# An encoder layer's kernel on one core: products of chunks made once, attention's q and k in natural order

**Profile.** One profiled execution on the slowest core, in us unless ns is written; L12 is line 12 of the kernel. 1 busy time (PEld: TensorE's weight loads), 2 busy tenths in 40 slices (PEclk: granted clock), 3 DMA queues, 4 the chain that ended last, 5 costly groups with the idle time before them and its releaser, 6 DMA issues.

```text
span 1989.6 us, 27114 instructions
## 1 busy us (share of the span) xinstructions
PE 1947.4 (98%) x9089; PEld 1589.4 (80%) x9089; DVE 1384.3 (70%) x2791; ACT 889.3 (45%) x1422; POOL 222.0 (11%) x240
## 2 busy tenths in 40 slices
PE   8999999999999999999999999999999899999999
PEld 6888887888888888888887878787787677777787
DVE  7677868678768768767767575665666857667655
ACT  6554335344335435334453335545446463455222
POOL 0241000110110010010000111110110111111111
PEclk9999999999999999999999999999999899999999
DMA  6676543564564465365369864462655836347554
GB/s 210 218 272 229 190 160 113 139 151 126 134 162 119 108 159 148 107 159 148 115 206 369 208 154 92 116 175 50 169 121 131 263 75 191 99 119 209 104 117 106
DMA packets 159337, 310.37 MB, mean 156 GB/s; under 512 B 17072, under 2 KB 36048, under 8 KB 155488
## 3 DMA queue, kind: packets, MB, share of 16 engines
q1 hardware_dynamic: 128432, 247.81, 37.8%
q0 software_dynamic: 28608, 53.49, 17.3%
q10 hardware_dynamic: 2160, 7.34, 1.0%
HBM read 198.60 MB, written 118.37 MB: 159 GB/s over the span
## 4 chain that ended last, share of the span: by engine, by line
PE 84%; DMA 5%; DVE 5%; issue 4%; ACT 1%; SPq 0%; POOL 0%; DVEq 0%; ACTq 0%; POOLq 0%
PE ps L816 22%; PE ps L820 21%; PE ps L818 21%; PE ps L1019 3%; PE ps L988 2%; PE ps L1005 2%; DMA arena<-rot_dram 1%; PE ps L957 1%; PE ps L913 1%; PE ps L922 1%; PE ps L916 1%; PE ps L1023 1%; DMA rot_dram<-arena 1%; ACT w_hi L1056 1%; PE ps L1021 1%
## 5 line engine op out<-in xcount | busy, mean ns | idle before, releaser
L816 PE MATMUL ps<-t_hi,w_hi 128*128 128x512 f32 x2184 | 872.0, 399 | 24.4 <-issue 9.7
L820 PE MATMUL ps<-t_hi,w_lo 128*128 128x512 f32 x2184 | 853.5, 391 | 0.0
L818 PE MATMUL ps<-t_lo,w_hi 128*128 128x512 f32 x2184 | 853.2, 391 | 0.0
L816 PEld LDWEIGHTS ps<-t_hi,w_hi 128*128 128x128 f32 x2184 | 411.5, 188 | 125.3 <-issue 45.9
L820 PEld LDWEIGHTS ps<-t_hi,w_lo 128*128 128x128 f32 x2184 | 411.2, 188 | 87.7
L818 PEld LDWEIGHTS ps<-t_lo,w_hi 128*128 128x128 f32 x2184 | 412.1, 189 | 79.6
L1340 DVE TENSOR_TENSOR w_lo<-s_tmp,w_hi 128x512 fp32r<-128x512 f32 x312 | 221.5, 710 | 180.0 <-ACT w_hi L1056 169.2
L1056 ACT CAST w_hi<-s_tmp 128x512 fp32r<-128x512 f32 x312 | 193.9, 622 | 292.7 <-PE ps L820 273.2
L1340 DVE TENSOR_TENSOR w_lo<-w_raw,w_hi 128x512 fp32r<-128x512 f32 x234 | 165.4, 707 | 146.9 <-ACT w_hi L1056 140.6
L1056 ACT CAST w_hi<-w_raw 128x512 fp32r<-128x512 f32 x234 | 145.4, 621 | 225.4 <-PE ps L820 225.3
L413 POOL DMA_DIRECT2D fin_dram<-xt x32 | 28.1, 878 | 850.8 <-ACT xt L1069 829.7
(11 more groups left out here) (225 smaller groups left out, 2390.5 us busy)
## 6 DMA issues: line engine op xcount, KB each, us to landing
w_raw<-w_all_dram SPq DMA_DIRECT2D x320, 256.0 KB, 4.0
fin_dram<-xt SPq DMA_DIRECT2D x128, 256.0 KB, 4.3
fin_dram<-xt POOLq DMA_DIRECT2D x128, 256.0 KB, 5.0
arena<-fin_dram SPq DMA_DIRECT2D x64, 512.0 KB, 7.3
outT_dram<-xt POOLq DMA_DIRECT2D x60, 256.0 KB, 4.1
arena<-xT_dram SPq DMA_DIRECT2D x44, 256.0 KB, 6.0
arena<-xT_dram SPq DMA_DIRECT2D x16, 512.0 KB, 4.4
outT_dram<-xT_dram SPq DMA_DIRECT2D x16, 512.0 KB, 5.4
```

The lines of the kernel that those rows point to most:

```text
L816: nc.tensor.matmul(ps[:, bank, :], hi, t_hi[:, n, k, :], start=new and k == 0, stop=False, skip_group_check=True)
L818: nc.tensor.matmul(ps[:, bank, :], hi, t_lo[:, n, k, :], start=False, stop=False, skip_group_check=True)
L820: mm = nc.tensor.matmul(ps[:, bank, :], lo, t_hi[:, n, k, :], start=False, stop=k == KP - 1, skip_group_check=True)
```

**Timings so far.**

- time, median of 3 runs: 1998.57 us (1993.58 to 1999.31)
- time of the profiled execution: 1991.36 us
- its span: 1989.6 us
- TensorE matmul (PE) busy: 1947.4 us, 98%
- TensorE weight load (PEld) busy: 1589.4 us, 80%
- VectorE (DVE) busy: 1384.3 us, 70%
- ScalarE (ACT) busy: 889.3 us, 45%
- GpSimd (POOL) busy: 222.0 us, 11%
- chain that ended last: PE 84%, DMA 5%, DVE 5%, issue 4%, ACT 1%

**Task.**

```python
proj = einsum('bsd,df->bsf', rmsnorm(x, norm_w), w_in)    # split into q_a, k_a, v_a, z_a, q_m, k_m, v_m, ...
qa = rope_partial(rmsnorm(q_a, q_norm_w));  ka = rope_partial(rmsnorm(k_a, k_norm_w))
for window, dil in ((128, 1), (512, 4), (2048, 16)):
    o, lse = dilated_band_attention(qa, ka, va, dil, window // (2 * dil))
# the three are mixed by a softmax over lse, then multiplied by silu(z_a)

# mLSTM, chunk by chunk, forward and once more backward:
s = einsum('bhtd,bhsd->bhts', qc, kc) * w_intra
num = w_inter * einsum('bhtd,bhde->bhte', qc, C) + einsum('bhts,bhse->bhte', s, vc)
C_new = decay * C + einsum('bhs,bhsd,bhse->bhde', wk, kc, vc)

y = concatenate([attn, hm]);  out = x + einsum('bsf,fd->bsd', y, w_out)
```

**Patch.** In the mLSTM, k times q and the turned k are made for each of the 8 chunks in the forward walk, each chunk into its own columns of PSUM, and the backward walk reads them there. In attention, v is turned without being scaled, and the copy from PSUM multiplies by the norm of each token (kept as columns, which four small transfers bring from DRAM): four pieces on ScalarE in place of one copy, and two operations on VectorE as before. q and k stay in natural order of tokens; TensorE takes the classes with a step of four elements, and the 64 keys at the edge are now contiguous. The row norms keep natural order too on their way through DRAM.

```diff
+        v_cols, edge_cols = xq, epsx[0:CLASSES * EDGE, 0, 0:2]
...
+                if u == 58:
+                    sp.wait_ge(x_norm, 1)
+                    sp.dma_start(xrs_dram, xrs[0:1, :]).then_inc(xrs_out, 16)
+                if u == 100:
...
+                    for half in range(2):
+                        sp.dma_start(v_cols[:, 4 * half:4 * half + 4],
+                                     xrs_dram[0, half * HALF:(half + 1) * HALF].rearrange("(n r) -> n r", r=CLASSES)
+                                     ).then_inc(v_cols_in, 16)
+                        lo = HALF if half == 0 else HALF - CLASSES * EDGE
+                        sp.dma_start(edge_cols[:, half:half + 1], xrs_dram[0, lo:lo + CLASSES * EDGE].unsqueeze(1)
+                                     ).then_inc(v_cols_in, 16)
...
-                        sp.dma_start(rs_dram[h, i].rearrange("r b n -> b r n"),
-                                     qk_rs[i * TB:(i + 1) * TB].rearrange("p (r n) -> p r n", r=CLASSES)
-                                     ).then_inc(rs_out, 16)
+                        sp.dma_start(rs_dram[h, i], qk_rs[i * TB:(i + 1) * TB]).then_inc(rs_out, 16)
...
-            def step_inputs(j, n):
-                c, d = chunk_of(n), n // TB
+            def chunk_inputs(j, c):
+
                 cols = slice(c * P, (c + 1) * P)
-                if n == 0:
+                if c == 0:
                     pe.wait_ge(k_in, 16 * (j + 1))
                     pe.wait_ge(q_in, 16 * (j + 1))
+                    pe.wait_ge(m_v, 2 * j + 2)
                     if j == 0:
                         pe.wait_ge(g_dve, GD_COLS)
-                if 16 * j + n > 0:
-                    pe.wait_ge(m_ops, 16 * j + n)
-                    pe.wait_ge(m_kw, 16 * j + n)
-                nc.tensor.matmul(ps[:, 6, 2 * P:3 * P], kT[:, cols], qT[:, cols], start=True, stop=True)
-                nc.tensor.transpose(ps[:, 7, 0:P], kT[:, cols], ident[:]).then_inc(m_x, 1)
+                if 16 * j + c > 0:
+                    pe.wait_ge(m_ops, 16 * j + c)
+                    pe.wait_ge(m_kw, 16 * j + c)
+                nc.tensor.matmul(flat(6)[:, cols], kT[:, cols], qT[:, cols], start=True, stop=True)
+                nc.tensor.transpose(flat(2)[:, cols], kT[:, cols], ident[:]).then_inc(m_x, 1)
...
-                    if 0 <= n < STEPS:
-                        step_inputs(j, n)
+                    if 0 <= n < TB:
+                        chunk_inputs(j, n)
...
             def value_transposes(h):
-                pe.wait_ge(a_vs, h + 1)
+                pe.wait_ge(v_raw, 16 * (h + 1))
...
-                q = a_q[:, c * 256 + h * P:c * 256 + (h + 1) * P]
-                edge = P if h == 0 else P - EDGE
-                nc.tensor.matmul(ps[:, 4, :], q, by_class(a_k)[:, :, h * P:(h + 1) * P], start=True, stop=True)
-                nc.tensor.matmul(ps[:, 5, 0:CLASSES * EDGE], q,
-                                 by_class(a_k)[:, :, edge:edge + EDGE].rearrange("p r n -> p n r"),
+                q = to_class(a_q)[:, c, h * P:(h + 1) * P]
+                edge = HALF if h == 0 else HALF - CLASSES * EDGE
+                nc.tensor.matmul(ps[:, 4, :], q, to_class(a_k)[:, :, h * P:(h + 1) * P], start=True, stop=True)
+                nc.tensor.matmul(ps[:, 5, 0:CLASSES * EDGE], q, a_k[:, edge:edge + CLASSES * EDGE],
                                  start=True, stop=True)
-                nc.tensor.matmul(ps[:, 5, CLASSES * EDGE:MASK_B], q,
-                                 a_k[:, c * 256 + (1 - h) * P:c * 256 + (2 - h) * P], start=True, stop=True
-                                 ).then_inc(a_s, 1)
+                nc.tensor.matmul(ps[:, 5, CLASSES * EDGE:MASK_B], q, to_class(a_k)[:, c, (1 - h) * P:(2 - h) * P],
+                                 start=True, stop=True).then_inc(a_s, 1)
...
-                nc.scalar.activation(chunkbuf[:, i, 3, :], ps[:, 7, 0:P], ACT.Copy,
+                nc.scalar.activation(chunkbuf[:, i, 3, :], flat(2)[:, c * P:(c + 1) * P], ACT.Copy,
                                      scale=chunkbuf[:, i, 0, end:end + 1]).then_inc(m_kw, 1)
...
-                    nc.scalar.copy(vtok[:, 0:4, :], ps[:, 2, :].rearrange("p (b d) -> p b d", d=P)
-                                   ).then_inc(a_va, 1)
+                    act.wait_ge(v_cols_in, 64)
+                    for b in range(4):
+                        nc.scalar.activation(vtok[:, b, :], ps[:, 2, b * P:(b + 1) * P], ACT.Copy, scale=v_cols[:, b:b + 1]
+                                             ).then_inc(a_va, 1)
...
-                nc.vector.scalar_tensor_tensor(by_class(out), to_class(raw), w, by_class(out),
-                                               ALU.mult, ALU.mult).then_inc(a_rope, 1)
+                nc.vector.scalar_tensor_tensor(out, raw, w, out, ALU.mult, ALU.mult).then_inc(a_rope, 1)
...
-                if at == 10:
-                    dve.wait_ge(v_raw, 16 * (h + 1))
-                    nc.vector.tensor_tensor(v_at, v_at, xrs[:], ALU.mult).then_inc(a_vs, 1)
...
-                    nc.vector.tensor_copy(vtok[:, 4:8, :], ps[:, 3, :].rearrange("p (b d) -> p b d", d=P)
-                                          ).then_inc(a_vd, 1)
+                    dve.wait_ge(v_cols_in, 64)
+                    nc.vector.tensor_tensor(vtok[:, 4:8, :], ps[:, 3, :].rearrange("p (b d) -> p b d", d=P),
+                                            v_cols[:, 4:8].unsqueeze(2).to_broadcast([P, 4, P]), ALU.mult).then_inc(a_vd, 1)
```

More of the change, by code:

```diff
@@ L146, in prepared_in, with build_program @@
     return u + 2 if u + 2 < UNITS else None
-def build_program(nc, xT, w_all, w_gates, vecs, norm_cols, m_cols, att_mask, rope, eye, tri, fin, y_dram, t_dram, ty_dram, eps_dram, rows_dram, rs_dram,
+def build_program(nc, xT, w_all, w_gates, vecs, norm_cols, m_cols, att_mask, rope, eye, tri, fin, xrs_dram, y_dram, t_dram, ty_dram, eps_dram, rows_dram, rs_dram,
                   rot_dram, outT):
@@ L256, in build_program @@
         psS = ps[:, 4:6, :].rearrange("p b k -> p (b k)")
-        def by_class(row):
-            return row.rearrange("p (r n) -> p r n", r=CLASSES)
         def to_class(row):
@@ L303, in build_program @@
         x_norm = sem("x_norm")
+        xrs_out = sem("xrs_out")
+        v_cols_in = sem("v_cols_in")
         g_act = sem("g_act")
@@ L353, in build_program @@
         a_rope = sem("a_rope")
-        a_vs = sem("a_vs")
         a_zs = sem("a_zs")
@@ L498, in gate_stores @@
                     sp.dma_start(eps_dram, spread1[0:2 * TB, 0, :]).then_inc(rows_out, 16)
+                if u == 58:
+                    sp.wait_ge(x_norm, 1)
+                    sp.dma_start(xrs_dram, xrs[0:1, :]).then_inc(xrs_out, 16)
+                if u == 100:
+                    sp.wait_ge(xrs_out, 16)
+                    sp.wait_ge(x_cols, 7)
+                    sp.wait_ge(x_rms, 1)
+                    sp.wait_ge(x_pe, 2)
+                    for half in range(2):
[5 more added lines that the diff above has]
+                                     ).then_inc(v_cols_in, 16)
                 if u == 83:
@@ L561, in mlstm_loads @@
                     if j > 0:
-                        sp.wait_ge(m_x, 16 * j)
+                        sp.wait_ge(m_x, 8 * j)
                         sp.wait_ge(m_ops, 16 * j)
@@ L625, in attention_loads @@
                     sp.wait_ge(a_ss, h + 1)
-                    sp.dma_start((a_q, a_k)[i], rs_dram[h, i].rearrange("r b n -> (r b n)").unsqueeze(0)
+                    sp.dma_start((a_q, a_k)[i], rs_dram[h, i].rearrange("b n -> (b n)").unsqueeze(0)
                                  .to_broadcast([P, SEQ])).then_inc(bc_in[i], 16)
@@ L998, in prob_transposes @@
                 if i == 0:
-                    pe.wait_ge(a_va, g + 1)
+                    pe.wait_ge(a_va, 4 * g + 4)
                     pe.wait_ge(a_vd, 2 * g + 2)
@@ L1158, in m_step @@
                 act.wait_ge(m_w, 16 * j + n + 1)
-                act.wait_ge(m_x, 16 * j + n + 1)
+                act.wait_ge(m_x, 8 * j + c + 1)
                 end = 0 if d else P - 1
-                nc.scalar.activation(chunkbuf[:, i, 3, :], ps[:, 7, 0:P], ACT.Copy,
+                nc.scalar.activation(chunkbuf[:, i, 3, :], flat(2)[:, c * P:(c + 1) * P], ACT.Copy,
                                      scale=chunkbuf[:, i, 0, end:end + 1]).then_inc(m_kw, 1)
@@ L1611, in m_operands @@
                 nc.vector.tensor_copy(decay[:, i:i + 1], spread[i][:, 1, end:end + 1])
-                dve.wait_ge(m_x, 16 * j + n + 1)
+                dve.wait_ge(m_x, 8 * j + c + 1)
                 dve.wait_ge(m_w, 16 * j + n + 1)
-                nc.vector.tensor_tensor(chunkbuf[:, i, 1, :], ps[:, 6, 2 * P:3 * P], chunkbuf[:, i, 0, :], ALU.mult
+                nc.vector.tensor_tensor(chunkbuf[:, i, 1, :], flat(6)[:, c * P:(c + 1) * P], chunkbuf[:, i, 0, :], ALU.mult
                                         ).then_inc(m_ops, 1)
@@ L1775, in attention_dve @@
                         dve.wait_ge(rows_out, 96)
```

(21 more changed lines are left out.)

**Estimate beforehand.** The prediction took TensorE to bound the kernel, busy for 1947.4 of 1989.6 us. Its terms summed as 1998.6 - 10.6 + 2 - 1 = 1989.0 us, range 1980 to 2001 us.

**Outcome.** The kernel now needs 3.6% more time.

The change made the kernel slower: 2067.23 us in the median (2064.94 to 2068.51) against 1996.9 us (1993.58 to 1999.31), a ratio of 1.0356 with a 95% interval of 1.0341 to 1.0371.

What follows compares the result with a forecast made beforehand.

Steps and rivals of the forecast that it cites:

- The products of the recurrence made once: Recurrence: score matmul and k transposition made for 8 chunks instead of 16 steps, so 32 pairs of 0.33 us go, 10.6 us.
- Streamed k with a step of four is nearly free: Attention scores: streaming k with a step of four elements was taken as nearly free, judging by the edge matmul's 0.21 us.
- The rival course: Attention scores: a step of four makes streamed k cost twice, adding up to 64 us, or 2053 us; chance 13 in 100.
- The bound of 1.6 ns a column: Attention scores: most that streamed k could cost, from the edge matmul's 0.105 us a pass for 64 columns.
- q with a step of four: Attention scores: loading q with a step of four elements was allowed 2 us, since value transposes already take such an operand.
- VectorE relieved, TensorE barely waiting for it: Attention: cheaper normalising write and one pass over v less, but TensorE waited only 2.2 us for that write; net 1 us.

**Why the prediction was wrong.**

The forecast was 1989 us; 2067.23 us were measured against 1996.9. The main cause is that the score matmuls of attention stream k with a step of four float32 elements: one wide matmul of 128x512 took 1.79 us instead of 0.86, and with k taken side by side and all else of the change kept, the kernel took 1999.39 us, 67.8 us less. The profiles have 88 us more work in the scores, 8 us less waiting in attention and 10.5 us less in the recurrence, together about 70 us. The medians differ by 70.3 us, the two profiled executions by 73.6, of which some 3 us lie in the stages between and after these two.

- *The products of the recurrence made once: 32 pairs of 0.33 us, 10.6 us, all on TensorE's path.* Right. That part alone gave 1985.41 us against 1995.95, or 10.5 us, and in the whole change the stage went from 622.0 to 611.5 us.
- *Streamed k with a step of four is nearly free.* This step failed: the term was put at nothing. Its one hint was the old edge matmul: 64 columns that lie far apart, in two passes, took 0.21 us, as much as two passes of 128 plain columns. That is the price of twice the columns, and no reason was given for leaving it out. With the step, 0.89 us a pass of 512 columns was measured, 1.75 ns a column, against 0.43 us without. At that price 64 columns take 0.11 us, just what that row showed a pass. With q and k both side by side the same 64 columns took 0.17 us in two passes, 0.09 us each, so at so few columns a free step and a double price lie only about 0.02 us apart. The row could hardly tell "free" from "double", so the expensive reading deserved far more than the chance of 13 in 100 that it got.
- *The rival course: a step of four doubles the streaming, 2053 us.* Right in kind, 14 us short. The bound of 1.6 ns a column was a little low, and the sum held only 2 us for q; the 8 us less of waits, of which it had 1, hid part of the shortfall. With steps of 1, 2, 4 and 8 elements the entry of a pass of 512 columns lasted 620, 640, 1086 and 1106 ns, so nearly the whole price is there once neighbouring columns are 16 bytes apart; a step of three was not run.
- *q with a step of four: 2 us, because the value transpositions already load such an operand at no visible price.* Mis-sized: with q's columns side by side and k's step kept, the kernel took 2049.6 us in one run, 17.6 us less than with both steps, and a query tile's scores 0.24 us less, 15 us for 64 tiles. The transposition was the wrong witness. Its step shows in a load entry of 212 ns, against 140 to 143 ns for transpositions without a step, and its pass hardly changes (284 ns against 273), so it says nothing of a streamed k. Nor does it stand in for q: the load entry of the window matmul went from 192 to 330 ns, and this did not hide behind passes of 64 or 128 columns. With k side by side and q at a step the window matmul took 0.52 us, against 0.24 in the kernel before, while the wide one, with 512 columns a pass, stayed at 0.86 us.
- *VectorE relieved, TensorE barely waiting for it: 1 us.* Low in size. The normalising write went from 2.05 to 1.28 us, and TensorE's idle time in attention from 16.5 to 8.6 us. With k side by side and the rest of the change kept it was 11.3 us, so part of the gain came without k's longer scores, which leave VectorE more time. How that part divides between the lighter VectorE and q's longer loads the runs do not show.

The two prices of the step do not simply add up. The timelines give 2.68 us a query tile with both steps, 2.44 with k's alone, 1.66 with q's alone and 1.30 to 1.31 with neither. The wide matmul takes the same 1.78 to 1.79 us with k's step whether q has one or not. The window one took 0.48 us with k's step, 0.52 with q's and 0.61 with both, so there the time is neither the sum of the two prices nor only the larger; why is left open.

The layout that the change gave up put a permutation into VectorE's write, at 0.77 us each (2.05 less 1.28), on an engine that was 70% busy. The new one puts the gather into TensorE, at 98%, and there it is paid again for every query tile: 16 cheaper writes stand against 64 tiles of 1.37 us more.

**What to carry to other kernels.**

Before a permutation moves from a write done once into the operand of a matmul, count how often the matmul reads it: here 16 writes became 0.77 us cheaper and 64 tiles of scores 1.37 us dearer. A row is evidence that an access pattern costs nothing only where that operand sets the pace of its row and has the same role, streamed or loaded; where it does not, work out what the row would have shown at double the price, and keep the two readings apart until a row tells them from each other. A change of two independent halves is worth splitting: here the half of the recurrence alone gives 1985.41 us against 1995.95.

**What the runs showed of the hardware.**

- Streaming float32 columns into a matmul had, but for 20 ns, two prices: the entries of passes of 512 columns lasted 620 and 640 ns with columns 4 and 8 bytes apart, 1086 and 1106 ns with columns 16 and 32 bytes apart.
- Weight loads with a step of 16 bytes were hidden in a matmul of long passes and showed in one of short ones: with k side by side, q's step left the matmul of 512 columns at 0.86 us and took that of 128 columns from 0.24 to 0.52 us, whose load entry grew from 192 to 330 ns.
- The same step in the load of a transposition gave entries of 212 ns against 140 to 143 without, and eight in a row ended within 1.13 us, at most 0.14 us each. Here a transposition did not stand in for a matmul when a step was priced.
